# Norm chunks, squares and rotary products moved in a two-block transformer, and a third unit of context products ahead of the latents

## What was changed

In the tails of the norms, chunks 3 and 4 of the first stream are made ahead of a split of weights, and VectorE makes chunk 7 together with 5 and 6, ahead of two splits and of the second stream's variance. The context's squares are made in ffn 3 beside the unit of `f0 == 16` and not at the down products. At the second block's entry a third unit (`gate` columns 256 to 511) makes its context products ahead of the latents' products, all three are split ahead of the layer norm, and the latents' eight squares are added by eight products with the matrix of 1/1024 in the middle of that unit; GpSimd has no part in it. In the MLA mixer the products for the keys' rotary part come after the first `uq` unit, and each `rotated` product comes one unit later (the last one after two heads of `uk`).

```diff
--- before.py
+++ after.py
@@ -343,6 +343,14 @@
         self.mean(self.norming, 1, self.m["tmp"][:, S:2 * S])
         self.norming = None
 
+    def latents_mean(self):
+
+        ps = self.bank("mean", "lat", 0, alone=self.k.use["first", "ln5"])
+        for d in range(DC):
+            self.q.wait_ge(*self.at("x_square", "lat", d, 0))
+            self.mm(ps[:, 0:S], self.m["mean_w"][:, :], self.k.tmp_chunks()[:, d, 0:S], d == 0, d == DC - 1,
+                    *([("full", ("mean", "lat", 0))] if d == DC - 1 else ()))
+
     def mean(self, name, s, total):
         ps = self.bank("mean", name, s)
         self.q.wait_ge(*self.at("ones"))
@@ -423,6 +431,8 @@
                     self.start_products([(w[:, :, 0:2 * P], [(name, i, 0), (name, i, 1)])
                                          for name, w in (("gate", gate), ("up", up))], epoch)
                     names = []
+                elif i == 4 and f0 == 2:
+                    names = ["up"]
                 for name in names:
                     w = gate if name == "gate" else up
                     keys = [(name, i, f0), (name, i, f0 + 1)]
@@ -506,9 +516,12 @@
         units.append(self.take(up[:, :, 0:2 * P]))
         banks.append([self.bank("up", 4, 0), self.bank("up", 4, 1)])
         self.accumulate(*units[1][1:], [b[:, S:2 * S] for b in banks[1]], DC, context, [(), ()])
-        self.mean("lat", 0, self.m["tmp"][:, 0:S])
-        for name, (unit, hi, lo), taken in zip(("gate", "up"), units, banks):
-            events = [[("full", (name, 4, 0))], [("full", (name, 4, 1)), ("used", unit)]]
+        units.append(self.take(gate[:, :, 2 * P:4 * P]))
+        banks.append([self.bank("gate", 4, 2), self.bank("gate", 4, 3)])
+        self.accumulate(*units[2][1:], [b[:, S:2 * S] for b in banks[2]], DC, context, [(), ()],
+                        midway=self.latents_mean)
+        for (name, f), (unit, hi, lo), taken in zip((("gate", 0), ("up", 0), ("gate", 2)), units, banks):
+            events = [[("full", (name, 4, f))], [("full", (name, 4, f + 1)), ("used", unit)]]
             self.accumulate(hi, lo, [b[:, 0:S] for b in taken], DC, latents, events)
 
     def pilot(self, name):
@@ -784,12 +797,18 @@
         self.project(("mla_kr",), w_in[:, 512:576], 64, xk, n)
         self.latent_sum("kv", 7680 + 3 * S, 1, n)
 
-        self.q.wait_ge(*self.at("rope"))
-        self.q.wait_ge(*self.at("free", ("mla_kr", 0)))
-        ps = self.bank("kr")
-        self.mm(ps[:, 0:n], b["dup"], b["kr"][0:ROPE, :], True, True, ("full", ("kr",)))
-        ps = self.bank("kr_turned")
-        self.mm(ps[:, 0:S], b["dup_rotate"], b["kr"][0:ROPE, 0:S], True, True, ("full", ("kr_turned",)))
+        def key_rope():
+            self.q.wait_ge(*self.at("rope"))
+            self.q.wait_ge(*self.at("free", ("mla_kr", 0)))
+            ps = self.bank("kr")
+            self.mm(ps[:, 0:n], b["dup"], b["kr"][0:ROPE, :], True, True, ("full", ("kr",)))
+            ps = self.bank("kr_turned")
+            self.mm(ps[:, 0:S], b["dup_rotate"], b["kr"][0:ROPE, 0:S], True, True, ("full", ("kr_turned",)))
+
+        def rotate(j):
+            self.q.wait_ge(*self.at("free", ("uq", j, 2)))
+            ps = self.bank("rotated", j)
+            self.mm(ps[:, 0:S], b["rotate"], b["spare"][:, 0:S], True, True, ("full", ("rotated", j)))
 
         w_uq = a["mla_w_uq_2"][0].rearrange("(k p) n -> p k n", p=P)
         for c in range(3):
@@ -806,9 +825,10 @@
                     w = [t[:, c, part * P:(part + 1) * P] for t in (hi, lo)]
                     self.mm3(ps[:, 0:S], w, (b["cq_hi"][:, c, :], b["cq_lo"][:, c, :]), c == 0, c == 2,
                              *(events if c == 2 else ()))
-            self.q.wait_ge(*self.at("free", ("uq", j, 2)))
-            ps = self.bank("rotated", j)
-            self.mm(ps[:, 0:S], b["rotate"], b["spare"][:, 0:S], True, True, ("full", ("rotated", j)))
+            if j:
+                rotate(j - 1)
+            else:
+                key_rope()
         unit, hi, lo = self.take(a["mla_w_uk_2"][0].rearrange("(k p) n -> p k n", p=P))
         self.q.wait_ge(*self.at("latent_lo", "kv", 0))
         for h in range(MLA_HEADS):
@@ -816,6 +836,8 @@
             w = [t[:, 0, h * P:(h + 1) * P] for t in (hi, lo)]
             events = [("full", ("uk", h))] + ([("used", unit)] if h == MLA_HEADS - 1 else [])
             self.mm3(ps[:, 0:n], w, (b["ckv_hi"], b["ckv_lo"]), True, True, *events)
+            if h == 1:
+                rotate(MLA_HEADS // 2 - 1)
         att = self.k.mla_attention()
         def scores(item, banks, events):
             pair, t = item
@@ -944,8 +966,8 @@
         self.rms_chunks(name, layer, shift, 0, (0, 1, 2))
         for d in (d0, d0 + 1):
             residual(d, 1)
+        self.rms_chunks(name, layer, shift, 0, (3, 4))
         self.take()
-        self.rms_chunks(name, layer, shift, 0, (3, 4))
         for _ in range(late):
             self.take()
         for d in (d0 + 2, d0 + 3):
@@ -1075,6 +1097,8 @@
                 elif i == 4 and f0 == 0:
                     self.first_products()
                     names = 0
+                elif i == 4 and f0 == 2:
+                    names = 1
                 elif self.norming:
                     self.norm_start()
                     names = 0
@@ -1096,6 +1120,9 @@
                     done += 1
                 if i == 0 and f0 == 4:
                     self.transpose_in("ctx", 1)
+                elif i == 3 and f0 == 16:
+                    for d in range(DC):
+                        self.feed_norm("ctx", d, (1,))
             self.stat_free = [("h", i, last - 1)]
             if last == FC:
                 self.q.e.preload_act_table_set("natural_log_exp_and_others")
@@ -1104,8 +1131,8 @@
             for d0 in range(0, DC - 4 if by_stream else DC, 2):
                 for f0, f1 in parts:
                     self.take()
-                    if i == 3 and d0 == 0:
-                        self.context_norm(parts.index((f0, f1)))
+                    if i == 3 and d0 == 0 and f1 == last:
+                        self.context_norm()
                 layer = out_norm[0:2] == "ln"
                 for d in (d0, d0 + 1):
                     self.residual([("x", i, g, d, s) for s in streams],
@@ -1119,22 +1146,19 @@
                 self.h_free = [("full", ("down", i, g, DC - 1, 1))]
         self.chunk_free = {}
 
-    def context_norm(self, part):
-        if part == 0:
-            for d in range(DC):
-                self.feed_norm("ctx", d, (1,))
-        elif part == 2:
-            self.chunk_free = {}
-            self.root("ctx", 1, S)
-            self.rms_chunks("r40", 0, 0, 1, range(DC))
-            self.stat_free = self.tmp_free = [("in", "r40", DC - 1, 1)]
+    def context_norm(self):
+        self.chunk_free = {}
+        self.root("ctx", 1, S)
+        self.rms_chunks("r40", 0, 0, 1, range(DC))
+        self.stat_free = self.tmp_free = [("in", "r40", DC - 1, 1)]
 
     def first_products(self):
-        self.take(2)
-        self.layer_norm("ln5", 5, split=False, meanwhile=lambda: self.take(1), feed="lat")
+        self.take(3)
+        self.layer_norm("ln5", 5, split=False, meanwhile=lambda: self.take(2), feed="lat")
         self.root("lat", 0, 0, silu_next=True)
         self.rms_chunks("r40", 0, 0, 0, range(DC))
         self.stat_free = self.tmp_free = [("in", "r40", DC - 1, 0)]
+        self.take(1)
         self.split_to(self.taken + 2)
 
     def layer_norm(self, name, index, permuted=False, split=True, meanwhile=None, feed=None):
@@ -1580,8 +1604,8 @@
         self.rms_chunks(name, name, layer, shift, 0, (0, 1, 2))
         add(d0, 1)
         add(d0 + 1, 1)
+        self.rms_chunks(name, name, layer, shift, 0, (3, 4))
         self.take()
-        self.rms_chunks(name, name, layer, shift, 0, (3, 4))
         add(d0 + 2, 1)
         add(d0 + 3, 1)
         self.in_late = chunk_free[1] if chunk_free else self.in_free
@@ -1591,12 +1615,11 @@
 
         name, layer, i, shift, scale = self.norming
         self.norming = None
-        self.rms_chunks(name, name, layer, shift, 0, (5, 6))
+        self.rms_chunks(name, name, layer, shift, 0, (5, 6, 7))
         for _ in range(self.late):
             self.take()
         self.take(SPLIT_SLOTS - 1)
         self.variance(name, 1, ("mean", name, 1), 1.0, RMS_EPS, S)
-        self.rms_chunks(name, name, layer, shift, 0, (7,))
         self.newton(name, 1, S)
         for _ in range(early):
             self.take(SPLIT_SLOTS - 1)
@@ -1844,22 +1869,22 @@
                                                                  (s,), out_norm), 1)
                 self.h_free = [("full", ("down", i, g, DC - 1, 1))]
 
-    def context_norm(self, part):
-        if part == 2:
-            self.rms_gain("ctx", 0, 0, 1)
-            self.variance("ctx", 1, ("mean", "ctx", 1), 1.0, RMS_EPS, S)
-            self.newton("ctx", 1, S)
-            self.rms_chunks("r40", "ctx", 0, 0, 1, range(DC))
```

(13 more changed lines are left out.)

## What the kernel has to compute

```python
def _swiglu(x, w_gate, w_up, w_down):
    return (jax.nn.silu(x @ w_gate) * (x @ w_up)) @ w_down
...
        h_l = rmsnorm(x_l, norm_g[layer, 1]) * (1 + mod_l[:, 4]) + mod_l[:, 3]
        h_c = rmsnorm(x_c, norm_g[layer, 1]) * (1 + mod_c[4]) + mod_c[3]
...
def apply_axial_rope(x, cos, sin):
    xf = x.astype(jnp.float32)
    a, b, cc, d = jnp.split(xf, 4, axis=-1)
    rot = jnp.concatenate([-b, a, -d, cc], axis=-1)
    return (xf * cos + rot * sin).astype(x.dtype)
```

## The kernel as it stood

| | |
|---|---|
| time, median of 3 runs | 2935.76 us (2933.73 to 2937.37) |
| the profiled execution, its own time | 2935.6 us |
| its span | 2933.8 us |
| TensorE matmul busy | 2829.1 us (96%) |
| TensorE weight load busy | 2586.9 us (88%) |
| VectorE busy | 1769.3 us (60%) |
| ScalarE busy | 1150.9 us (39%) |
| GpSimd busy | 150.2 us (5%) |
| mean granted TensorE clock | 0.984 of full speed |

### Its profile

How to read it: one execution, slowest core, us unless ns; L and a number is a source line. 1 busy time by engine, 2 the same in 40 slices (tenths; PEclk the granted TensorE clock), 3 DMA queues, 4 the chain that set the end, 5 groups by cost and what they waited for, 6 DMA issues and landing times.

```text
span 2933.8 us, 45051 instructions
## 1 busy us (share of the span) xinstructions
PE 2829.1 (96%) x19106; PEld 2586.9 (88%) x19106; DVE 1769.3 (60%) x2683; ACT 1150.9 (39%) x1847; POOL 150.2 (5%) x117
## 2 busy tenths in 40 slices
PE   9998999999999899899999999999999999989999
PEld 8998999999999799888889868888888888877899
DVE  7777776776455677765554544655547743364654
ACT  4435444444455544432223353322224222245443
POOL 0000000000122101000001031000000000000000
PEclk9999999999999899999999999999999999999999
DMA  9654665767544266443443401434433542232452
GB/s 302 215 190 130 207 217 171 229 218 232 173 146 144 72 227 212 149 160 114 157 129 113 131 31 58 142 124 144 139 112 129 168 155 92 77 93 75 157 182 94
DMA packets 409422, 441.00 MB, mean 150 GB/s; under 512 B 20418, under 2 KB 370054, under 8 KB 409094
## 3 DMA queue, kind: packets, MB, share of 16 engines
q1 hardware_dynamic: 409078, 437.67, 46.5%
q10 hardware_dynamic: 144, 0.46, 0.0%
HBM read 433.11 MB, written 4.98 MB: 149 GB/s over the span
## 4 chain that ended last, share of the span: by engine, by line
PE 82%; DVE 4%; ACT 2%; POOL 1%; issue 1%; POOLq 0%; DVEq 0%; ACTq 0%
PE bank L270 81%; PE bank L281 1%; DVE lo L1530 1%; POOL tmp L2295 1%; DVE tmp L1646 0%; DVE in_lo L1657 0%; ACT in_hi L990 0%; ACT hi L931 0%; DVE tmp L1878 0%; DVE soft L2021 0%; POOL work L2282 0%; DVE tmp L1900 0%; DVE stat L1631 0%; DVE stat L1633 0%; DVE stat L1628 0%
## 5 line engine op out<-in xcount | busy, mean ns | idle before, releaser
L270 PE MATMUL bank<-in_hi,hi 128*128 128x256 f32 (+1 forms) x3760 | 1195.8, 318 | 53.4 <-DVE in_lo L1657 22.7
L270 PE MATMUL bank<-in_lo,hi 128*128 128x256 f32 (+1 forms) x3760 | 1186.0, 315 | 0.0
L270 PE MATMUL bank<-in_hi,lo 128*128 128x256 f32 (+1 forms) x3760 | 1185.8, 315 | 0.0
L1530 DVE TENSOR_TENSOR lo<-raw,hi 128x1024 fp32r<-128x1024 f32 (+4 forms) x712 | 797.6, 1164 | 361.5 <-ACT hi L931 360.9
L931 ACT ACTIVATE hi<-raw 128x1024 fp32r<-128x1024 f32 (+4 forms) x712 | 673.0, 995 | 597.9 <-PE bank L270 568.6
L270 PEld LDWEIGHTS bank<-in_hi,hi 128*128 128x128 f32 x3760 | 726.2, 193 | 107.3 <-issue 36.4
L270 PEld LDWEIGHTS bank<-in_hi,lo 128*128 128x128 f32 x3760 | 726.1, 193 | 42.4
L270 PEld LDWEIGHTS bank<-in_lo,hi 128*128 128x128 f32 x3760 | 726.7, 193 | 41.3
L270 PE MATMUL bank<-h_hi,hi 128*128 128x256 f32 (+1 forms) x1608 | 502.0, 312 | 2.2 <-DVE h_lo L1951 2.1
L270 PE MATMUL bank<-h_hi,lo 128*128 128x256 f32 (+1 forms) x1608 | 499.1, 310 | 0.0
L270 PE MATMUL bank<-h_lo,hi 128*128 128x256 f32 (+1 forms) x1608 | 498.9, 310 | 0.0
(11 more groups left out here) (154 smaller groups left out, 1800.8 us busy)
## 6 DMA issues: line engine op xcount, KB each, us to landing
raw<-in_ffn_w_up SPq DMA_DIRECT2D x88, 1024.0 KB, 5.4
raw<-in_ffn_w_gate SPq DMA_DIRECT2D x87, 1024.0 KB, 5.4
raw<-in_ada_w SPq DMA_DIRECT2D x72, 1024.0 KB, 5.2
raw<-in_ffn_w_down SPq DMA_DIRECT2D x64, 1024.0 KB, 5.0
raw<-in_attn_w_qkv SPq DMA_DIRECT2D x36, 1024.0 KB, 5.0
raw<-in_ffn_w_down SPq DMA_DIRECT2D x20, 768.0 KB, 4.3
raw<-in_ab_w_in SPq DMA_DIRECT2D x8, 1024.0 KB, 5.5
raw<-in_ffn_w_down SPq DMA_DIRECT2D x15, 512.0 KB, 3.5
```

What stands on the lines that cost most here:

```text
L270: done = self.q.e.matmul(out, lhs, rhs, start=start, stop=stop)
L1530: self.q.e.tensor_tensor(lo[:, part], raw[:, part], hi[:, part].bitcast(F32), ALU.subtract).then_inc(*self.mark("lo_split", ("lo_half", j, ...
```

## Forecast, written ahead of the run

The prediction took TensorE, busy 2829 of 2934 us, as the bound. Its gains, 4 + 1 + 3 + 7 + 3 = 18 us, counted as 16 for overlap, gave 2920 us, range 2913 to 2929.

## On the chip

Faster: a run takes 1.0% less time than it did.

| | before | after |
|---|---|---|
| time, median (range) | 2935.62 us (2933.73 to 2937.37) | 2906.12 us (2903.18 to 2907.94) |
| ratio to before, 95% interval | | 0.9899 (0.9882 to 0.9916) |
| the profiled execution, its own time | 2935.6 us | 2903.18 us |
| its span | 2933.8 us | 2901.4 us |
| TensorE matmul busy | 2829.1 us | 2817.9 us |

The kernel became 29.5 us faster (1.0%); 16 us were forecast, and the time lies under the stated range. The profiled execution of the kernel after is the fastest of its four, so the two spans differ by 32.4 us.

A forecast was written before the change was run, and what follows sets the result against it.

The forecast's parts named there:

- TensorE bounds, and its waits and its own work alone count: Whole kernel: TensorE, busy 2829 of 2934 us, sets the time; only its waits and work gained or lost count.
- The entry, 4 us and 1 for the clock: Second block's entry: third unit's products fill 9.2 us of TensorE idling; 4 us gained, 1 more for less lower-clock time.
- The context's squares, 3 us: Two other GpSimd waits share 5.9 us; the one for the context's squares goes, gaining 3 us.
- The norm tails, 7 us: Four norm tails: TensorE's wait for chunk 7 behind the variance, 2 us each, would be 8; taken as 7.
- The rotary products, 3 us: MLA: 3.6 us of waits for ScalarE's evacuation lie behind other products; some returns in the attention; 3 us gained.
- A discount of 2 us for overlap: Whole sum: the terms give 18 us, of which 16 are counted because of overlap.
- The clock as 1 us in the whole sum: Only at the second block's entry, mean clock 0.84, is less time at the lower clock counted, as 1 us.
- The feared opposite: Tails and entry: TensorE waits for weight halves 2 to 3 us more than it gains; 2943 us; chance of slower 0.04.

## Review

### Why the prediction was wrong in its size

The main cause of the 29.5 us is that gaps of TensorE between ffn 3 and the end of MLA closed, 42.2 us of idle time to 19.8 us, and that with them went the time at half clock that stood in and behind them, 26.7 us to none. Of the four parts the norm tails are the largest, and in them the place of chunk 7, which VectorE scaled only behind the second stream's variance. With one part put back at a time the kernel took, over the 2906.1 us of the change:

| part put back | time | over the changed kernel | forecast for the part |
|---|---|---|---|
| norm tails, both moves | 2920.65 us | 14.5 us | 7 us |
| norm tails, chunk 7 alone | 2918.86 us | 12.7 us | |
| third unit and squares at the entry | 2912.09 us | 6.0 us | 5 us |
| MLA's rotary products | 2911.31 us | 5.2 us | 3 us |
| context's squares | 2909.91 us | 3.8 us | 3 us |

The four parts sum to 29.5 us. That the sum meets the whole so closely is luck: the ratio intervals are 0.0013 to 0.0017 to either side, 4 to 5 us, and the changed kernel has its own of that size. By the ratios to the kernel before, as measured beside each run, the parts are 15.6, 7.3, 6.2 and 4.1 us, 33 us together. Overlap between them isn't seen, and one of a few us isn't excluded.

- **TensorE bounds, and its waits and its own work alone count.** Right, but one thing was missing: the rate at which it works behind a wait.
- **The entry, 4 us and 1 for the clock.** Right in size: 6.0 us. Its idle time fell from 9.2 to 1.5 us in the stretch from 1222 to 1246 us, the eight float32 sums took 3.3 us in place of 0.4 us for one, 2.9 us more, where 3 were estimated. The clock there was forecast as 1 us; the trace shows 10.2 us at half clock before, with TensorE idle for 5.0 us of them, so that at most 2.6 us, half of the rest, could be won.
- **The context's squares, 3 us.** Near, in part by luck: 3.8 us. It was taken as half of two waits of 5.9 us; the wait was 3.4 us, and the change brings one of 1.0 us for VectorE in its place, 2.5 us less. In the profile with the squares put back 3.3 us at half clock stand behind the wait, which can be the rest and which nobody forecast.
- **The norm tails, 7 us.** This term failed; it is 14.5 us. The chain of waits behind one mean (2590.26 to 2592.22 us) was read, multiplied by four, and lowered to 7. The 8 us of four such gaps were real (8.7 us of waits came back with chunk 7 alone). But such a gap isn't all that TensorE idles in a tail: the four tails have 2.9, 2.3, 2.9 and 2.3 us more idle time before than after, 10.4 us, since chunks ahead of chunk 7 came late as well. And the clock comes on top, the other 4 us: behind these gaps three stretches of 3.4 us at half clock stand in the trace before, none after. With chunk 7 alone put back behind the variance, 12.7 us returned.
- **The rotary products, 3 us.** Somewhat low: 5.2 us. The wait for ScalarE's evacuations was 5.1 us with the old order and 1.7 us with the new one, and the old order had 3.4 us at half clock behind the longest wait.
- **A discount of 2 us for overlap.** Nothing in the runs calls for it, but 2 us are less than they can separate.
- **The clock as 1 us in the whole sum.** This is the mechanism that was missed. The kernel before with useless products in its gaps, and its useful work in the old order, took 2927.55 us against 2935.19 us (0.9975, 0.9966 to 0.9984). So 7.6 us can be had from the clock alone, with no useful product moved. In its trace 3.4 us at half clock were left of 27 us. Where TensorE was busy throughout, 30 products took 5.36 us with half clock for 3.4 us and 3.86 us at full clock, 1.5 us for 3.4 us. In the largest stretch, 1238.5 to 1248.7 us, TensorE was idle for 5.0 us, and the wait for the first normed chunk is 4.4 us long there at half clock; in the changed kernel the same work, from the mean at 1236.36 us to the latents' first product at 1240.72 us, takes 4.4 us at full clock. The Trainium skill, "TensorE: Matmul & The Clock Gate", section "Terms", prices time at a lowered clock at its length times the missing share; by that rule 23 us less at half would be worth an estimated 12 us. The runs agree with it as a bound: 7.6 us were measured, and 1.5 us for 3.4 us of busy products, where the rule makes it 1.7 us.

A ledger of the two profiled executions, between ffn 3 and the end of MLA: 22.4 us less idle time; about 10.9 us from the clock, an estimate (26.7 us at half, less the 5.0 us of it in which TensorE was idle, by one half); against it 3.3 - 0.4 us for the sums and 48 products of 512 columns made as 96 of 256, 11.7 - 9.9 us by their spacing of 0.122 and 0.206 us. That is 28.6 us. Between the same instructions (1055.35 to 2722.32 us before, 1053.53 to 2690.22 us after) the time became 30.3 us shorter, so 1.7 us are not accounted for. Of the other 2 us of the 32.4 us between the two spans, 1.8 us arose ahead of the change, where the two executions differ in their time at half clock; the medians differ by 29.5 us.

The feared opposite, that the moved chunks would starve TensorE of split weights, and that the kernel would take 2943 us, is there in a small way only: two waits of 1.0 us, at 1180 us, for VectorE's accumulation that the modulation needs, and at 1259 us, behind the splits of the units after the entry. The earlier start outweighs them. (The 2943 us don't follow from their own terms either: 2 to 3 us at four tails and the entry would be 10 to 15 us, 2946 to 2951 us.)

What stays open: what decides whether a gap of about 2 us brings a stretch at half clock. The same gap ahead of MLA's first products did in the kernel before and didn't with only the tails put back, and a gap of 2.5 us that the changed kernel has near 1812 us had one behind it in the profiles with the context's squares and with chunk 7 put back, and none in the profile of the changed kernel. How much of a single part's 4 to 6 us is clock was not measured for each part.

### What to carry to other kernels

Count a gap of TensorE twice: once as idle time, and once more for the products behind it, which may run at half clock (here 3.4 us at half clock cost 1.5 us, behind some gaps and not behind others); look for it in the rows of granted clock behind every gap, short ones too. In a norm that is made in chunks, no chunk that the next products need should stand in VectorE's program behind a result for which TensorE itself must still deliver a product. And read a whole tail's idle time by stretch, not one gap of the chain, before multiplying it by the number of tails.

### What the runs showed of the hardware that had not been expected

Useless products in TensorE's gaps made the kernel 7.6 us faster: the granted clock of the entry rose from 0.84 to 1.00 although GpSimd's sum came no earlier. Gaps of 1.8 to 2.7 us were followed by 3.4 us at half clock in some executions and not in others. The four executions of the changed kernel, whose mean granted clock was 0.991, 0.988, 0.988 and 0.990, took 2903.2, 2907.9, 2907.5 and 2904.7 us: the slower ones have the lower clock, which fits that the clock makes much of this scatter and doesn't prove it.
